# Query projection: VectorE copies each slot's result out of PSUM, and ScalarE squares the copy

## The chip, the cores and the metric

The kernel is one program that runs on all 8 cores of one Trainium2 chip. The cores do not exchange data; each computes 64 of the 512 tokens. The metric is the device time of the slowest core, in microseconds. Each core has a tensor engine (PE in the profile), a vector engine (DVE), a scalar engine (ACT), GpSimd (POOL) and a queue of DMA issues (SP). Each of them takes its own instructions in the order in which they are written, and they meet only at semaphores.

## The reference, cut to what matters

Two decoder layers, d_model 2048, sequence 512, fp32. The change touches the query path of the first one:

```
z = u @ w_in;  c_q = z[:, :512]                       # low-rank latent of the queries
q = (rmsnorm(c_q, q_norm_g) @ w_q_up).reshape(..., 16 heads, 192)
q = apply_rope_tail(rmsnorm(q, qn_g), cos, sin)       # last 64 of each head are rotated
s = q . k * scale;  mask;  softmax;  o = pr . v       # 16 heads
```

`rmsnorm(q)` needs, for each token and head, the sum of the squares of the 192 values of `q`. That sum is what the squares below compute.

## The kernel before, in words

**Tiling.** Each core has 66 rows of its own (64 tokens and 2 before them). The weights come from HBM in 176 slots, streamed by SP (L507) into raw buffers. Every slot passes through a chain of two engines before it may be used, since each fp32 product is made as three products of rounded halves: ACT writes the rounded part `w_hi` (L943, `prefetch` of the scalar block), DVE the rest `w_lo` (L1266, `prefetch` of the vector block), and PE then multiplies with both (L552 to L554). `w_hi` and `w_lo` are rings of 3 slots (`RING`). So ACT rounds slot s only when PE is done with slot s-3 (`weights_used`), DVE waits for ACT's `weights_hi`, and PE for DVE's `weights_split`.

**Stages.** ckv, cq, gate (16 slots), q (8 slots, `PAIRS`), keys, scores, values over 16 heads, then out-projection, embedding gate, convolution mixer and so on. The stage of the change is q. A slot of it is 128x1536; PE multiplies the turned latent `cqT` with it in 12 matmuls of 384 columns into bank d % 2 of PSUM (two banks in turn), which gives two heads of `q`.

**The q loops.** PE, ACT and DVE each run a loop over i = 0..7, written out by hand. In pass i ACT takes the result of slot i-1 (`take_queries`: a copy of 66x384 from PSUM to `q_raw`, L1043, then two squares of 66x192 out of PSUM, each with its sum, L1049; the second releases the bank through `dense_taken`), and then rounds slot i+2 of the stage (from i = 6 on these are the first slots of the key stage, 2048 wide). DVE in pass i writes `w_lo` of slot i+2. In pass 5 there is more: PE has turned four heads' pairs after slot 4 (`turn_queries`), ACT rounds them (L1058), DVE makes their rest (L1400), and after its `w_lo` DVE rotates the first 8 heads (`rotate_queries(0)`, L1432 to L1438, on `q_raw`). After the loop ACT takes slot 7 and rounds the turned rotary part (L1061); DVE makes its rest (L1399), rotates the other 8 heads, computes `var_q` (L1459), and both go on to the keys (L1082, L1083 on ACT, L1463 on DVE). The order on each engine is the order of the text; nothing is planned at run time.

Of the kernel before, what the change touches and what calls it, by code (L numbers as in the profile page):

```python
# [23 lines left out]
ACT = mybir.ActivationFunctionType  # L24
# [11 lines left out]
TOK = OWN + HALO  # L36
# [3 lines left out]
PAIRS = HEADS // 2  # L40
# [31 lines left out]
QCOLS = 2 * QKH  # L72
# [6 lines left out]
FIRST, WIDTH, STAGE_OF = {}, [], []  # L79
# [49 lines left out]
DENSE = {}  # L129
# [107 lines left out]
def build(nc, A, out):  # L237
    ctx = ExitStack()
    with ctx:
# [3 lines left out]
        def sem(name):  # L243
            return ctx.enter_context(nc.semaphore(name))
# [98 lines left out]
        q_raw, q_rot, kr_rot, kr_tmp = (B[n] for n in ("q_raw", "q_rot", "kr_rot", "kr_tmp"))  # L343
# [11 lines left out]
        banks = ctx.enter_context(nc.psum_tensor("banks", [P, 8, 512], F32))  # L355
        K_BANK, SUMS_BANK, S_BANK, U_BANK, IDLE_BANK, E_BANK = 4, 5, 6, 4, 4, 4
        STAT_COL = 300

        def sems(*names):
            return [sem(n) for n in names]  # L360
# [5 lines left out]
        weights_hi, weights_split, weights_used = sems("weights_hi", "weights_split", "weights_used")  # L366
# [11 lines left out]
        var_ready, root_ready, vector_step = sems("var_ready", "root_ready", "vector_step")  # L378
        kr_ready, cq_normed, q_roped, q_masked = sems("kr_ready", "cq_normed", "q_roped", "q_masked")

        e_done, dense_taken = sems("e_done", "dense_taken")
        turned, turn_hi = sems("turned", "turn_hi")
        turn_split = sems("turn_split0", "turn_split1")

# [16 lines left out]
        def col(name, n=0, width=1, rows=P):  # L401
            at = COLS[name] + n
            return cols[0:rows, at:at + width]
# [25 lines left out]
        def tile4(bank, width):  # L429
            return banks[:, bank, 0:PER * width].rearrange("p (k n) -> p k n", k=PER)  # L430
# [5 lines left out]
        def turn_bank(n):  # L436
            return 2 + n % 2
# [109 lines left out]
        def _(pe):  # L547
            def three(dst, still, moving, start, stop):

                sh, sl = still  # L550
                mh, ml = moving
                pe.matmul(dst, sh, mh, start=start, stop=False)  # L552
                pe.matmul(dst, sh, ml, start=False, stop=False)  # L553
                return pe.matmul(dst, sl, mh, start=False, stop=stop)  # L554

            def open_dense(d):

                if d >= 2:
                    pe.wait_ge(dense_taken, d - 1)
# [12 lines left out]
            for k in range(KT):  # L572
                s = FIRST["ckv"] + k // 2
# [79 lines left out]
            def turn_queries(half, part):  # L653

                pe.wait_ge(dense_taken, DENSE["q"] + (half + 1) * PAIRS // 2)
                if part:
                    pe.wait_ge(q_roped, half + 1)
                for g in range(half * GROUPS // 2, (half + 1) * GROUPS // 2):
                    n = TURN_Q[g, part]
                    open_turn(n)  # L660
                    for i in range(GROUP):
                        h = g * GROUP + i
                        src = q_rot[0:TOK, h].rearrange("p a f -> p (a f)") if part else q_raw[0:TOK, h, 0:NOPE]
                        mm = pe.transpose(banks[:, turn_bank(n), i * TOK:(i + 1) * TOK], src, ident[0:TOK, 0:TOK])
                    mm.then_inc(turned, 1)
# [3 lines left out]
            wait_turn(pe, TURN["cq"])  # L669
            for i in range(PAIRS):  # L670
                d, s = DENSE["q"] + i, FIRST["q"] + i
                open_dense(d)
                pe.wait_ge(weights_split, s + 1)
                for n in range(LT):
                    w = slice(n * QCOLS, (n + 1) * QCOLS)
                    mm = three(banks[0:TOK, d % 2, 0:QCOLS], (cqT_hi[:, n, :], cqT_lo[:, n, :]),
                               (w_hi[:, s % RING, w], w_lo[:, s % RING, w]), n == 0, n == LT - 1)
                mm.then_inc(weights_used, 1)
                if i in QUERY_TURNS_AFTER:
                    turn_queries(0, QUERY_TURNS_AFTER[i])  # L680
# [243 lines left out]
        def _(act):  # L924
# [88 lines left out]
            for j in range(CHUNKS):  # L1013
# [7 lines left out]
                for q in range(SPC):  # L1021
                    for n in GATE_TURNS_TAKEN.get((j, q), ()):
                        act.wait_ge(turned, n + 1)
                        if n == TURN["cq"]:
                            for m in range(LT):
                                ins = act.activation(cqT_hi[:, m, :], banks[:, turn_bank(n), m * TOK:(m + 1) * TOK],
                                                     ACT.Copy, scale=col("qg", m))
                        elif n == TURN["kr"]:
                            act.activation(kr_lo[ROPE:], mask[ROPE:, 0:T], ACT.Copy)
                            ins = act.activation(kr_hi[:], banks[:, turn_bank(n), :], ACT.Copy)  # L1030
                        else:
                            ins = act.activation(cT_hi[:, n, :], banks[:, turn_bank(n), :], ACT.Copy, scale=col("kvg", n))
# [5 lines left out]
                                       scale=c_scale[:, q:q + 1]).then_inc(c_normed, 1)  # L1038

            def take_queries(i):  # L1040
                s, bank = FIRST["q"] + i, (DENSE["q"] + i) % 2
                act.wait_ge(weights_used, s + 1)
                act.activation(q_raw[0:TOK, 2 * i:2 * i + 2, :].rearrange("p h f -> p (h f)"), banks[0:TOK, bank, 0:QCOLS],  # L1043
                               ACT.Copy)

                act.wait_ge(dense_taken, DENSE["q"] + i - 3)
                for h in range(2):
                    at = slice(h * QKH, (h + 1) * QKH)
                    ins = act.activation(banks[0:TOK, IDLE_BANK + i % 4, at], banks[0:TOK, bank, at], ACT.Square,  # L1049
                                         accum_out=ss_q[0:TOK, 2 * i + h:2 * i + h + 1])  # L1050
                ins.then_inc(dense_taken, 1)

# [75 lines left out]
            for p in range(STEPS):  # L1128
# [18 lines left out]
                if 0 <= p - SCORE_LAG < PAIRS:  # L1147
                    h = 2 * (p - SCORE_LAG)
# [99 lines left out]
        def _(dve):  # L1248
# [21 lines left out]
            def step(ins):  # L1270

                steps[0] += 1
                ins.then_inc(vector_step, 1)
                dve.wait_ge(vector_step, steps[0])
# [120 lines left out]
            def lo_of(n, dst_lo, src, hi, scale):  # L1395

                dve.wait_ge(turn_hi, n + 1)
                if scale is None:
                    return dve.tensor_tensor(dst_lo, src, f32(hi), ALU.subtract)  # L1399
                return dve.scalar_tensor_tensor(dst_lo, src, scale, f32(hi), ALU.mult, ALU.subtract)  # L1400

            own = slice(0, TOK)
            for j in range(CHUNKS):
# [4 lines left out]
                for q in range(SPC):  # L1408
                    for n in GATE_TURNS_TAKEN.get((j, q), ()):
                        if n == TURN["cq"]:  # L1410
                            for m in range(LT):
                                ins = lo_of(n, cqT_lo[:, m, :], banks[:, turn_bank(n), m * TOK:(m + 1) * TOK],
                                            cqT_hi[:, m, :], col("qg", m))
                        elif n == TURN["kr"]:
                            ins = lo_of(n, kr_lo[0:ROPE], banks[0:ROPE, turn_bank(n), :], kr_hi[0:ROPE], None)
                        else:
                            ins = lo_of(n, cT_lo[:, n, :], banks[:, turn_bank(n), :], cT_hi[:, n, :], col("kvg", n))
# [7 lines left out]
            def rotate_queries(half):  # L1425

                n = HEADS // 2
                hs = slice(half * n, (half + 1) * n)
                dve.wait_ge(dense_taken, DENSE["q"] + (half + 1) * PAIRS // 2)
                part, once = q_raw[own, hs, NOPE:], q_rot[own, hs, 0, :]  # L1430
                low, high = slice(0, HALF), slice(HALF, ROPE)
                dve.tensor_tensor(once[:, :, low], part[:, :, high],  # L1432
                                  q_sin[own, low].unsqueeze(1).to_broadcast([TOK, n, HALF]), ALU.mult)
                step(dve.tensor_tensor(once[:, :, high], part[:, :, low],
                                       q_sin[own, high].unsqueeze(1).to_broadcast([TOK, n, HALF]), ALU.mult))
                step(dve.tensor_tensor(part, part, q_cos[own].unsqueeze(1).to_broadcast([TOK, n, ROPE]), ALU.mult))
                step(dve.tensor_tensor(once, once, part, ALU.add))
                dve.tensor_copy(q_rot[own, hs, 1, :], once).then_inc(q_roped, 1)  # L1438

            def rest_of_queries(half, part):  # L1440
                for g in range(half * GROUPS // 2, (half + 1) * GROUPS // 2):
                    heads, n = slice(g * GROUP, (g + 1) * GROUP), TURN_Q[g, part]
                    src = tile4(turn_bank(n), TOK)
                    if part == 0:
                        lo_of(n, qn_lo[:, heads, :], src, qn_hi[:, heads, :], qk_gain[:, 0:1]).then_inc(turn_split[n % 2], 1)
                    else:

                        lo_of(n, q_both[ROPE:, heads, :], src[ROPE:], q_both[ROPE:, heads, :], None).then_inc(
                            turn_split[n % 2], 1)

            for i in range(PAIRS):
                if i - 1 in QUERY_TURNS_AFTER:
                    rest_of_queries(0, QUERY_TURNS_AFTER[i - 1])
                prefetch(FIRST["q"] + i + RING - 1)
                if i == PAIRS // 2 + 1:
                    rotate_queries(0)
            rest_of_queries(0, QUERY_TURNS_AFTER[PAIRS - 1])
            rotate_queries(1)
            dve.tensor_scalar(var_q[own], ss_q[own], QKH * EPS, None, ALU.add).then_inc(var_ready, 1)  # L1459
# [180 lines left out]
            for u in range(len(UNITS) + 2 * TAIL_LAG):  # L1640
                ended = UNITS[u - 1] if 0 < u <= len(UNITS) else (("none", 0), 0)
                if ended[1] == SPC - 1 and ended[0][0] == "conv" and ended[0][1] % KINDS == 1:
                    d = DENSE["conv"] + ended[0][1]
# [108 lines left out]
```

## Time and profile before

| what | us |
|---|---|
| time, median of 3 runs | 671.96 |
| the three runs | 671.43, 671.96, 714.25 |
| the profiled execution: span of the slowest core (core 3), the one shown | 689.4 |
| the profiled execution: spans of the eight cores | 664.2 to 689.4 |
| PE, DVE, ACT busy, share of the span of 689.4 | 92%, 77%, 70% |
| mean rate of the DMA engines | 269 GB/s |

The span runs from the first to the last instruction of a core. Of the profiled execution only the spans are recorded, not a time with what lies around them. The row of granted clock says which share of TensorE's full speed (2.4 GHz) a core had; in this execution it differs from core to core, and with it the spans.

### The profile page before, as it was taken

The page shows a single profiled execution, that of the slowest core. Times are in us where ns is not written, and L with a number is a line of the kernel's source. Part 1 is how long each engine was busy: PE and PEld are TensorE (multiplying, and loading weights), DVE is VectorE, ACT ScalarE, POOL GpSimd, SP SyncE. Part 2 cuts the span into 40 slices and gives each one's busy share as a digit, 9 for nine tenths or more (in the row PEclk, how much of TensorE's full clock was granted, in tenths as well). Part 3 has the DMA queues.
Part 4 walks back from the last instruction along what each step waited for, and adds up shares of the span by engine and source line. Part 5 has one row for each costly group of instructions (what it writes and reads, how often), then busy time and mean ns, then how long its engine had stood idle before and what let it go on. Part 6 is the DMA issues. An engine that isn't in the chain of part 4 may idle for free.

```text
span 689.4 us, 8604 instructions; the slowest of 8 cores (664.2 to 689.4 us)
## 1 busy us (share of the span) xinstructions
PE 634.3 (92%) x3364; PEld 471.9 (68%) x3364; DVE 527.9 (77%) x556; ACT 480.9 (70%) x543; POOL 46.2 (7%) x32
## 2 busy tenths in 40 slices
PE   8999999989999999999999998898998987778785
PEld 8998565668898988866666555665766664656454
DVE  4977988774545353678998997989889887978876
ACT  6866877964655454677678775868676777876685
POOL 0001100021000000010000650000000000000000
PEclk9999999986788887889999999999999999999999
DMA  8985999992101137669989999999999999999992
GB/s 251 316 287 182 278 334 327 319 338 84 62 1 64 60 123 244 213 199 311 350 277 320 318 331 325 325 344 345 342 343 316 342 341 342 345 328 335 343 344 93
DMA packets 29511, 185.11 MB, mean 269 GB/s; under 512 B 3296, under 2 KB 4192, under 8 KB 9120
## 3 DMA queue, kind: packets, MB, share of 16 engines
q1 hardware_dynamic: 29184, 184.40, 80.6%
q8 instruction: 27, 0.44, 0.3%
q10 hardware_dynamic: 288, 0.16, 0.1%
q14 instruction: 12, 0.10, 0.1%
HBM read 184.03 MB, written 0.52 MB: 268 GB/s over the span
## 4 chain that ended last, share of the span: by engine, by line
PE 63%; DVE 14%; DMA 13%; ACT 7%; issue 2%; POOL 1%; ACTq 0%; POOLq 0%; DVEq 0%
PE banks L552 16%; PE banks L554 16%; PE banks L553 16%; DVE w_lo L1266 10%; DMA w_raw<-in_w_ple 7%; ACT w_hi L943 5%; PE banks L736 4%; DMA w_raw<-in_w_e 3%; DMA w_raw<-in_w_bout 3%; PE banks L615 2%; PE banks L616 2%; PE banks L706 2%; PE banks L878 1%; PE banks L568 1%; PE banks L723 1%
## 5 line engine op out<-in xcount | busy, mean ns | idle before, releaser
L1266 DVE TENSOR_TENSOR w_lo<-w_raw,w_hi 128x2048 fp32r<-128x2048 f32 (+2 forms) x108 | 237.8, 2215 | 52.7 <-ACT w_hi L943 52.5
L943 ACT ACTIVATE w_hi<-w_raw 128x2048 fp32r<-128x2048 f32 (+2 forms) x108 | 199.7, 1853 | 59.6 <-PE banks L554 35.0
L615 PE MATMUL banks<-w_hi,u_both 128*128 128x512 f32 x192 | 81.5, 424 | 27.9 <-DVE w_lo L1266 27.4
L616 PE MATMUL banks<-w_lo,u_both 128*128 128x512 f32 x192 | 78.0, 406 | 0.0
L1266 DVE TENSOR_TENSOR w_lo<-latent_raw,w_hi 128x2048 fp32r<-128x2048 f32 x28 | 63.9, 2290 | 11.0 <-ACT w_hi L943 10.9
L615 PEld LDWEIGHTS banks<-w_hi,u_both 128*128 128x128 f32 x192 | 37.3, 194 | 46.3 <-DVE w_lo L1266 24.1
L1266 DVE TENSOR_TENSOR w_lo<-key_raw,w_hi 128x2048 fp32r<-128x2048 f32 x27 | 61.5, 2289 | 5.1 <-ACT w_hi L943 4.9
L943 ACT ACTIVATE w_hi<-key_raw 128x2048 fp32r<-128x2048 f32 x27 | 51.6, 1916 | 19.4 <-PE banks L554 7.4
L943 ACT ACTIVATE w_hi<-latent_raw 128x2048 fp32r<-128x2048 f32 x28 | 53.6, 1916 | 13.9 <-PE banks L616 5.5
L552 PE MATMUL banks<-w_hi,u_hi 128*66 128x512 f32 x128 | 50.5, 395 | 1.9 <-DVE w_lo L1266 1.9
L554 PE MATMUL banks<-w_hi,u_lo 128*66 128x512 f32 x128 | 50.3, 393 | 0.0
L553 PE MATMUL banks<-w_lo,u_hi 128*66 128x512 f32 x128 | 50.3, 393 | 0.0
L616 PEld LDWEIGHTS banks<-w_lo,u_both 128*128 128x128 f32 x192 | 37.7, 196 | 7.0
L552 PE MATMUL banks<-w_hi,x_hi 128*128 128x288 f32 x128 | 38.0, 297 | 0.0
L553 PE MATMUL banks<-w_lo,x_hi 128*128 128x288 f32 x128 | 37.8, 295 | 0.0
L554 PE MATMUL banks<-w_hi,x_lo 128*128 128x288 f32 x128 | 37.6, 294 | 0.0
L615 PE MATMUL banks<-w_hi,yc_both 128*128 128x512 f32 x64 | 28.3, 442 | 8.8 <-DVE w_lo L1266 5.8
L552 PE MATMUL banks<-w_hi,xo_hi 128*66 128x512 f32 x80 | 31.9, 399 | 0.9 <-DVE w_lo L1266 0.9
L552 PE MATMUL banks<-cT_hi,w_hi 128*128 128x512 f32 x64 | 30.3, 474 | 1.6 <-DVE w_lo L1266 1.6
L554 PE MATMUL banks<-w_hi,xo_lo 128*66 128x512 f32 x80 | 31.5, 394 | 0.0
L553 PE MATMUL banks<-w_lo,xo_hi 128*66 128x512 f32 x80 | 31.4, 392 | 0.0
L554 PE MATMUL banks<-cT_hi,w_lo 128*128 128x512 f32 x64 | 29.1, 455 | 0.0
(282 smaller groups left out, 1400.3 us busy)
## 6 DMA issues: line engine op xcount, KB each, us to landing
w_raw<-in_w_conv SPq DMA_DIRECT2D x36, 1024.0 KB, 11.4
w_raw<-in_w_gate SPq DMA_DIRECT2D x16, 1024.0 KB, 7.8
w_raw<-in_w_ple SPq DMA_DIRECT2D x15, 1024.0 KB, 23.0
latent_raw<-in_w_conv SPq DMA_DIRECT2D x14, 1024.0 KB, 11.2
key_raw<-in_w_conv SPq DMA_DIRECT2D x14, 1024.0 KB, 11.6
latent_raw<-in_w_ple SPq DMA_DIRECT2D x8, 1024.0 KB, 16.0
w_raw<-in_w_bout SPq DMA_DIRECT2D x8, 1024.0 KB, 22.9
w_raw<-in_w_aout SPq DMA_DIRECT2D x7, 1024.0 KB, 6.7
```

Source lines behind the costliest of these rows:

```text
L552: pe.matmul(dst, sh, mh, start=start, stop=False)
L553: pe.matmul(dst, sh, ml, start=False, stop=False)
L554: return pe.matmul(dst, sl, mh, start=False, stop=stop)
L568: pe.matmul(banks[:, 7, 0:P], ones[:], ones[:], start=True, stop=True)
L615: pe.matmul(dst, still[0][:, k, :], mh, start=k == 0, stop=False)
L616: mm = pe.matmul(dst, still[0][:, k, :], ml, start=False, stop=k == KT - 1)
L706: mm = pe.matmul(banks[:, SUMS_BANK, m:m + 1], squares[:, i, t * P:(t + 1) * P], ones[:, 0:1], start=True, stop=True)
L723: pe.matmul(dst, r_hi[:, i * TT + t, :], ident_r[:], start=True, stop=False)
L736: mm = pe.matmul(dst[:, 0:moving.shape[-1]], still, moving, start=m == 0, stop=m == len(products) - 1)
L878: mm = pe.matmul(banks[:, turn_bank(n), i * OWN:(i + 1) * OWN], src[:, i * P:(i + 1) * P], fold[:], start=True, stop=True)
L943: act.activation(w_hi[:, s % RING, 0:WIDTH[s]], raw_slot(s), ACT.Copy).then_inc(weights_hi, 1)
L1266: dve.tensor_tensor(w_lo[:, s % RING, 0:WIDTH[s]], raw_slot(s), f32(w_hi[:, s % RING, 0:WIDTH[s]]), ALU.subtract).then_inc(weights_split, 1)
```

## The change

In each q slot the copy out of PSUM moves from ACT to DVE, under a new semaphore `q_copied`. ACT's squares read the copy in `q_raw` (SBUF) where they read PSUM before; they still write their unused result into PSUM. PE waits for the copy where it waited for the squares, before it reuses a bank. On DVE, `copy_queries(i - 1)` stands at the head of pass i, ahead of that pass's `w_lo`; the last copy follows the loop.

```diff
@@ sems
-        e_done, dense_taken = sems("e_done", "dense_taken")
+        e_done, dense_taken, q_copied = sems("e_done", "dense_taken", "q_copied")
@@ tensor block, query loop
-                open_dense(d)
+                if i < 2:
+                    open_dense(d)
+                else:
+                    pe.wait_ge(q_copied, i - 1)
@@ scalar block
             def take_queries(i):
-                s, bank = FIRST["q"] + i, (DENSE["q"] + i) % 2
-                act.wait_ge(weights_used, s + 1)
-                act.activation(q_raw[0:TOK, 2 * i:2 * i + 2, :].rearrange("p h f -> p (h f)"), banks[0:TOK, bank, 0:QCOLS],
-                               ACT.Copy)
-
+                act.wait_ge(q_copied, i + 1)
                 act.wait_ge(dense_taken, DENSE["q"] + i - 3)
                 for h in range(2):
                     at = slice(h * QKH, (h + 1) * QKH)
-                    ins = act.activation(banks[0:TOK, IDLE_BANK + i % 4, at], banks[0:TOK, bank, at], ACT.Square,
+                    ins = act.activation(banks[0:TOK, IDLE_BANK + i % 4, at], q_raw[0:TOK, 2 * i + h, :], ACT.Square,
                                          accum_out=ss_q[0:TOK, 2 * i + h:2 * i + h + 1])
                 ins.then_inc(dense_taken, 1)
@@ vector block
+            def copy_queries(i):
+
+                dve.wait_ge(weights_used, FIRST["q"] + i + 1)
+                dve.tensor_copy(q_raw[own, 2 * i:2 * i + 2, :].rearrange("p h f -> p (h f)"),
+                                banks[own, (DENSE["q"] + i) % 2, 0:QCOLS]).then_inc(q_copied, 1)
+
             for i in range(PAIRS):
+                if i:
+                    copy_queries(i - 1)
                 if i - 1 in QUERY_TURNS_AFTER:
                     rest_of_queries(0, QUERY_TURNS_AFTER[i - 1])
                 prefetch(FIRST["q"] + i + RING - 1)
                 if i == PAIRS // 2 + 1:
                     rotate_queries(0)
+            copy_queries(PAIRS - 1)
             rest_of_queries(0, QUERY_TURNS_AFTER[PAIRS - 1])
             rotate_queries(1)
```

## Rows read from the trace of the kernel before

**Rows 1.** The page's chain that ended last, by engine, core 3.
```profile
PE 63%; DVE 14%; DMA 13%; ACT 7%; issue 2%; POOL 1%; ACTq 0%; POOLq 0%; DVEq 0%
```

**Rows 2.** Timeline of ACT, core 3: start us, us, engine, line, operation.
```profile
127.36 0.48 ACT L1043 ACTIVATE q_raw<-banks 66x384 f32<-66x384 f32 x1
...
128.07 0.32 ACT L1049 ACTIVATE banks<-banks 66x192 f32<-66x192 f32 x1
...
128.41 1.48 ACT L943 ACTIVATE w_hi<-w_raw 128x1536 fp32r<-128x1536 f32 x1
129.78 0.48 ACT L1043 ACTIVATE q_raw<-banks 66x384 f32<-66x384 f32 x1
...
133.25 0.85 ACT L1058 ACTIVATE q_all<-banks,qk_gain 128x264 fp32r<-128x264 f32 x2
133.98 1.50 ACT L943 ACTIVATE w_hi<-w_raw 128x1536 fp32r<-128x1536 f32 x1
...
136.40 1.93 ACT L943 ACTIVATE w_hi<-own_raw 128x2048 fp32r<-128x2048 f32 x1
```

**Rows 3.** Timeline of DVE, core 3, in the q loop and behind it.
```profile
122.50 1.76 DVE L1266 TENSOR_TENSOR w_lo<-w_raw,w_hi 128x1536 fp32r<-128x1536 f32 x1 [1.56 <-ACT w_hi L943]
...
129.92 1.76 DVE L1266 TENSOR_TENSOR w_lo<-w_raw,w_hi 128x1536 fp32r<-128x1536 f32 x1 [0.67 <-ACT w_hi L943]
...
135.51 1.76 DVE L1266 TENSOR_TENSOR w_lo<-w_raw,w_hi 128x1536 fp32r<-128x1536 f32 x1 [0.60 <-ACT w_hi L943]
137.18 0.41 DVE L1432 TENSOR_TENSOR q_rot<-q_raw,q_sin 66x256 f32<-66x256 f32 x1
...
139.75 2.28 DVE L1266 TENSOR_TENSOR w_lo<-own_raw,w_hi 128x2048 fp32r<-128x2048 f32 x1
141.95 2.28 DVE L1266 TENSOR_TENSOR w_lo<-w_raw,w_hi 128x2048 fp32r<-128x2048 f32 x1
...
145.08 0.42 DVE L1432 TENSOR_TENSOR q_rot<-q_raw,q_sin 66x256 f32<-66x256 f32 x1
...
149.92 0.69 DVE L1463 TENSOR_TENSOR kT<-banks,kT 128x512 fp32r<-128x512 f32 x1 [0.57 <-ACT kT L1083]
```

**Rows 4.** Timeline of PE, core 3: q slot 3 starts; two neighbours of the key stage.
```profile
129.40 0.36 PE L552 MATMUL banks<-w_hi,cqT_hi 128*66 128x384 f32 x1 [0.15 <-DVE w_lo L1266]
...
155.37 0.63 PE L552 MATMUL banks<-cT_hi,w_hi 128*128 128x512 f32 x1
...
155.79 0.63 PE L553 MATMUL banks<-cT_lo,w_hi 128*128 128x512 f32 x1
```

**Rows 5.** DVE and ACT groups by form, core 3 (xcount | busy us, mean ns).
```profile
L1359 DVE COPY c_nat<-banks 128x576 f32<-128x576 f32 x2 | 1.5, 758 | 1.3 <-PE banks L554 1.3
L1438 DVE COPY q_rot<-q_rot 66x512 f32<-66x512 f32 x2 | 0.8, 423 | 0.1
L1004 ACT ACTIVATE banks<-c_nat 128x512 f32<-128x512 f32 x4 | 2.3, 580 | 0.0
L1082 ACT ACTIVATE squares<-banks 128x512 f32<-128x512 f32 x16 | 9.6, 598 | 27.9 <-PE banks L554 27.9
```

**Rows 6.** Span and mean granted clock of cores 4 and 6.
```profile
core 4: 667.0 us, clock 0.978
...
core 6: 683.4 us, clock 0.915
```

**Rows 7.** Core 4, two lines of DVE: durations ns, first and last start us.
```profile
L1438 DVE COPY q_rot<-q_rot x2: 423/424/424, 139.1 to 147.0; 66x512 f32<-66x512 f32 x2
L1626 DVE TENSOR_TENSOR work<-sigmoid,eT x4: 419/426/427, 646.7 to 663.9; 128x256 f32<-128x256 f32 x4
```

**Rows 8.** The same two lines on core 6.
```profile
L1438 DVE COPY q_rot<-q_rot x2: 423/424/425, 151.3 to 159.2; 66x512 f32<-66x512 f32 x2
L1626 DVE TENSOR_TENSOR work<-sigmoid,eT x4: 419/425/427, 662.1 to 680.3; 128x256 f32<-128x256 f32 x4
```

## The prediction

> **What bounds the kernel now.** The first view is the page's chain of waits that ended last: PE holds 63% of it and DVE, DMA and ACT share most of the rest [rows 1]. That says no more than that the bound moves from stage to stage, so the q stage has to be read by itself, in the timelines of its engines. On ACT a slot goes: copy at 127.36, second square at 128.07, rounding of the next weights at 128.41, next copy at 129.78, with no idle time noted at any of them [rows 2]. One period is 129.78 - 127.36 = 2.42 us. DVE starts `w_lo` 0.03 us after the rounding's end (128.41 + 1.48 = 129.89, start 129.92) and sat idle 0.67 us before it [rows 2, 3]. PE starts its slot when `w_lo` comes, after a short wait of 0.15 us [rows 4]. So ACT is full, DVE and PE wait a little, and the three form a pipeline: while DVE writes `w_lo` of one slot, ACT already copies and squares the next result.
>
> **What the change takes away.** On ACT one copy a slot. A square starts 0.34 us before what follows it (128.07 to 128.41), two take 0.68; the copy's share is 128.41 - 127.36 - 0.68 = 0.37 us [rows 2]. ACT's own work per slot falls to 2.42 - 0.37 = 2.05 us.
>
> **What it adds.** On DVE eight copies of 66x384 out of PSUM. The trace has none of that width. The copy of 576 columns out of PSUM takes 758 ns [rows 5], a DVE operation of 256 columns 0.42 us [rows 3]; between them 384 columns are 0.42 + 128 x 1.06 ns = 0.55 us, and I take that. The ends are 0.42 us (512 columns, but out of SBUF) and 0.76 us (576 columns) [rows 5]: over eight copies 1.0 us less or 1.7 us more. DVE has only 0.67 us idle a slot, but that is not what matters.
>
> **What it moves: the order.** Follow the two instruction streams. In pass i DVE copies slot i-1 and then writes `w_lo` of slot i+2, which waits for ACT's rounding of slot i+2. ACT in pass i squares slot i-1, which now waits for DVE's copy, and only then rounds slot i+2. In pass i+1 DVE's next copy stands behind that `w_lo`, and ACT's next squares wait for that copy, with the next rounding queued behind them. So each engine waits for the other once in every pass, and nothing of a pass can overlap the next: copy, squares, rounding, `w_lo`, copy. Before, ACT's copy waited for PE alone, whose result was ready, and this ring did not exist. The overlap between ACT and DVE, which hid 1.67 us of DVE's work in ACT's period, is what the change gives up.
>
> One round is copy 0.55, hand-over 0.03 (as measured from ACT to DVE; I use it both ways), squares 0.68, rounding 1.48, hand-over 0.03, `w_lo` up to the start of what follows 137.18 - 135.51 = 1.67 [rows 2, 3]. The sum is 4.44 us where it was 2.42.
>
> Now the stage in order. `w_lo` of pass 0 starts at 122.50 as before [rows 3], so copy 0 starts at 124.17. Copies 1 to 4 follow at 128.61, 133.05, 137.49 and 141.93. Pass 5 has more in the ring: ACT rounds the turned heads, 133.98 - 133.25 = 0.73 [rows 2] (DVE's rest of them fits beside the weights' rounding), and DVE rotates eight heads behind its `w_lo`, 139.75 - 137.18 = 2.57 [rows 3]. Before, DVE's idle time and a ring of three slots took most of that; now copy 5 stands behind it, at 141.93 + 4.44 + 0.73 + 2.57 = 149.67. Passes 6 and 7 handle weights of 2048 columns: rounding 1.93 [rows 2], `w_lo` 141.95 - 139.75 = 2.20 [rows 3], so 4.44 + 0.45 + 0.53 = 5.42 each: copy 6 at 155.09, copy 7 at 160.51. Squares of slot 7 end at 160.51 + 0.55 + 0.03 + 0.68 = 161.77. ACT rounds the turned rotary part (0.73, taken from the like pair), DVE makes the last rest (0.03 + 0.42), and the second rotation starts at 162.95. It started at 145.08 [rows 3]. **The stage ends 17.9 us later.**
>
> What is late next is the first pass of the keys. The rest of the second key, DVE's L1463, started at 149.92, 4.84 us after the rotation [rows 3]; at the same distance it now comes at 167.8. PE may begin that key only when the turns of the last eight heads are through, which wait for the squares of slot 7, so at about 163.4 (an estimate: 162.95 plus the turns). A key is 12 matmuls of 512 columns. At the lower level of the clock, 1.2 GHz, neighbours start 155.79 - 155.37 = 0.42 us apart [rows 4], 5.1 us in all; at 2.4 GHz half of it. In the first case ACT and DVE get the key at about 169.6 (a square and a rounding, 0.5 + 0.6, later), 1.8 us behind the 167.8; in the second they lose nothing. Delay: 17.9 to 19.7 us, and I take 18.5, since PE now idles half of each q slot, which favours the slow case, though not to its end.
>
> Costed at nothing: PE's wait on `q_copied` for a bank. Slot i+2 needs copy i, which ends 0.55 us after `w_lo` of slot i+2, so PE starts half a microsecond after the weights; it then has two rounds, 8.9 us, until its own result is wanted, against a slot of some 2 us (4 at the lower clock). Cover gone, this would be 0.5 us once. Also at nothing: no DMA is moved; SP's loads wait for `weights_split`, so they come later together with `w_lo`, and the raw slots are there already, because no rounding in these rows waits for a transfer [rows 2].
>
> **Is the delay passed on to the end?** The profiled execution holds the test. Core 6 comes to the q stage late, for a reason ahead of it: the last operation of its second rotation (L1438) starts at 159.2 where core 4 of the same die has 147.0, 12.2 us later; at the last output (L1626) it is 680.3 against 663.9, 16.4 us later, and the spans are 683.4 and 667.0 [rows 6 to 8]. A delay at this place is not made up behind it. I count it once, and keep the further 4 us for the range.
>
> **Against the profiled execution** the forecast is 689.4 + 18.5 = 707.9 us of span. That execution lies 17 us above the median of 671.96; its cores 4 and 6 show why, by their clocks [rows 6]. The delay is made of ACT and DVE instructions, equally long on both cores, so it is added to the median: 672.0 + 18.5 = **690.5 us**.
>
> **A rule on the two memories.** The rows show ACT reading SBUF and writing PSUM at 580 ns for 512 columns, and reading PSUM and writing SBUF at 598 ns [rows 5]; I therefore leave the squares at 0.34 us. The Trainium skill, Perfetto Trace Analysis, section Optimizing Scalar/DVE Operations, says that an operation pays about 93 ns of access on SBUF and 51 on PSUM on ScalarE, 60 and 125 on VectorE. By it this change moves both reads to the wrong side: a square would cost 0.04 us more, 16 of them 0.7 us, and the sum would be 691.2. No row here separates source from destination.
>
> **The rivals.**
> - *The ring does not close; ACT is only relieved.* If DVE's copy never held ACT up, the period would be that of the busiest engine: ACT 2.05, DVE 1.67 + 0.47 = 2.14. Eight slots gain 0.28 us each, 2 us: 670. It speaks for it that ACT is full and DVE has 0.67 us to spare [rows 2, 3]. The point from which it decides is the order of copy and `w_lo` on DVE: the copy would have to stand ahead of the wait for ACT's rounding of the slot before, and it stands behind. Chance 0.03; this ends on the side of no change.
> - *The delay is absorbed by the transfers of the last stages.* DMA has 13% of the chain, some 90 us [rows 1]. If those transfers were limited by the rate since long before, compute that comes later would find them landed; at half of the delay, +9 us, 681. Against it stand cores 4 and 6 [rows 7, 8]: there nothing was absorbed, and loads are issued when buffers come free, so they are later too. Chance 0.10.
> - *The clock makes it worse.* PE's idle halves leave it at 1.2 GHz into the keys, beyond the one key that I counted. Two further keys would be 24 matmuls at 0.21 us more, 5 us: 695.5. For it: core 6's delay grew by 4 us [rows 7, 8]. Chance 0.12.
> - The forecast, 685 to 694: chance 0.75.
>
> **How the numbers follow.** A measurement of this kernel can tell about 2% from no change, 13.4 us, so slower begins at 685.4. Forecast and clock case lie above (0.87, less 0.01 for the lower edge), the absorbed and the relieved case within, and 0.01 is left for faster. The range from 684 to 697 takes in the copy's bounds (-1.0, +1.7), the clock of the one key (-0.6, +1.2), the further 4 us seen on core 6, and leaves out the absorbed and the relieved case.
>
> **What would show each step.** The timeline of DVE in the q stage: copies near 0.55 us, 4.4 us apart, idle about 2.2 us before each `w_lo`, released by ACT's rounding. ACT: squares preceded by some 2.3 us idle, released by DVE's copy. Between copies 4 and 5 about 7.7 us. Second rotation 18 us later than at 145.08; PE's busy digits of this stage half of what they were. I am wrong if ACT still has no idle time there, if copies come 2.4 us apart, or if the rotation is 18 us late but the last output row is not.

## The result

The changed kernel takes 691.63 us (median of 4 runs; 671.79 before on the same chip), a ratio of 1.0295 with a 95% interval of 1.0277 to 1.0312: 19.8 us slower. Forecast were 690.5 us, range 684 to 697. Measured once more on another chip (e10 below) the ratio was 1.0308 [1.0288, 1.0327].

Some executions of every kernel run at a lower granted clock and take some per cent longer; ratios and single times below leave them out, and e4, e6 and e7, which have too few others, are read by their traces alone. Traces are compared core by core, before against after mostly on core 4, whose mean clock lies between 0.965 and 0.996 in every one of them. In the profiled execution after, the eight cores lie between 686.2 and 689.7 us at clocks of 0.962 to 0.971.

The page's chain that ended last, by engine, core 6 of the changed kernel, and who waited on ACT between 120 and 165 us (us in total, times, longest):

```profile
PE 53%; DMA 17%; DVE 17%; ACT 9%; issue 3%; POOL 0%; ACTq 0%; SPq 0%; DVEq 0%
...
ACT banks L1048 <- DVE q_raw L1453: 21.9, 8, 4.9
```

Against [rows 1] the chain is poorer in PE and richer in DVE and ACT. Part of that is the clock and not the change: the core of [rows 1] had a mean clock of 0.932, this one 0.966. The second line is the result in one row: ACT's squares wait eight times for DVE's copy, 21.9 us in all. Before, no instruction of ACT in the q loop has idle time noted in front of it [rows 2].

The timeline of ACT, core 6, one pass of the q loop (start us, us):

```profile
124.49 0.33 ACT L1048 ACTIVATE banks<-q_raw 66x192 f32<-66x192 f32 x1 [2.29 <-DVE q_raw L1453]
...
124.85 0.31 ACT L1048 ACTIVATE banks<-q_raw 66x192 f32<-66x192 f32 x1
...
125.20 1.47 ACT L946 ACTIVATE w_hi<-w_raw 128x1536 fp32r<-128x1536 f32 x1
128.96 0.33 ACT L1048 ACTIVATE banks<-q_raw 66x192 f32<-66x192 f32 x1 [2.29 <-DVE q_raw L1453]
```

The timeline of DVE, core 6, over the same stage:

```profile
123.91 0.55 DVE L1453 COPY q_raw<-banks 66x384 f32<-66x384 f32 x1
126.71 1.76 DVE L1265 TENSOR_TENSOR w_lo<-w_raw,w_hi 128x1536 fp32r<-128x1536 f32 x1 [2.25 <-ACT w_hi L946]
128.38 0.55 DVE L1453 COPY q_raw<-banks 66x384 f32<-66x384 f32 x1
...
141.79 0.55 DVE L1453 COPY q_raw<-banks 66x384 f32<-66x384 f32 x1
...
149.55 0.55 DVE L1453 COPY q_raw<-banks 66x384 f32<-66x384 f32 x1
...
160.41 0.55 DVE L1453 COPY q_raw<-banks 66x384 f32<-66x384 f32 x1
...
162.91 0.42 DVE L1431 TENSOR_TENSOR q_rot<-q_raw,q_sin 66x256 f32<-66x256 f32 x1
```

Read the two side by side. The copy ends at 124.46 and ACT starts at 124.49; ACT's rounding ends at 126.67 and DVE starts at 126.71; DVE's next copy ends at 128.93 and ACT starts at 128.96. Each engine idles while the other works, 2.29 and 2.25 us in every pass. A pass takes 128.38 - 123.91 = 4.47 us; before, DVE's `w_lo` came every 2.42 us with 0.67 of idle time in it [rows 3]. Between copies 4 and 5 lie 7.76 us, where the rotation is in the ring.

On core 4 the second rotation starts at 144.75 before (the row of core 4 that answers to 145.08 in [rows 3]) and at 163.19 after. The rows of DVE on core 4, rotation and second key before, rotation after; then the last output row and the span of core 4 after:

```profile
144.75 0.42 DVE L1432 TENSOR_TENSOR q_rot<-q_raw,q_sin 66x256 f32<-66x256 f32 x1
...
150.90 0.69 DVE L1463 TENSOR_TENSOR kT<-banks,kT 128x512 fp32r<-128x512 f32 x1 [1.89 <-ACT kT L1083]
...
163.19 0.42 DVE L1431 TENSOR_TENSOR q_rot<-q_raw,q_sin 66x256 f32<-66x256 f32 x1
...
L1634 DVE TENSOR_TENSOR work<-sigmoid,eT x4: 420/424/427, 668.2 to 684.8; 128x256 f32<-128x256 f32 x4
...
core 4: 687.9 us, clock 0.965
```

That is 18.4 us at the end of the q stage, 20.9 at the last output against [rows 7] and 20.9 in the span against [rows 6].

### The profile page after: what moved, and what is told of

Its sections match the earlier page's. It is cut to its first block, busy times and chain, and to the rows that moved or that the text cites. A ratio compares the mean times of both kernels' runs of the same rounds, so it can differ in the third digit from the quotient of the medians.

```text
span 689.7 us, 8612 instructions; the slowest of 8 cores (686.2 to 689.7 us)
## 1 busy us (share of the span) xinstructions
PE 619.6 (90%) x3364; PEld 455.1 (66%) x3364; DVE 531.2 (77%) x564; ACT 479.3 (69%) x535; POOL 46.3 (7%) x32
## 4 chain that ended last, share of the span: by engine, by line
PE 53%; DMA 17%; DVE 17%; ACT 9%; issue 3%; POOL 0%; ACTq 0%; SPq 0%; DVEq 0%
PE banks L552 14%; PE banks L554 14%; PE banks L553 14%; DVE w_lo L1265 12%; ACT w_hi L946 7%; DMA w_raw<-in_w_ple 7%; DMA key_raw<-in_w_conv 6%; DMA w_raw<-in_w_bout 3%; PE banks L739 3%; PE banks L615 2%; PE banks L616 2%; PE banks L709 2%; DMA ckv_raw<-in_w_ckv 1%; PE banks L881 1%; ACT banks L1048 1%
## 5 line engine op out<-in xcount | busy, mean ns | idle before, releaser
L946 ACT ACTIVATE w_hi<-key_raw 128x2048 fp32r<-128x2048 f32 x27 | 51.6, 1916 | 18.4 <-PE banks L554 6.2
L616 PEld LDWEIGHTS banks<-w_lo,u_both 128*128 128x128 f32 x192 | 38.1, 198 | 7.2
L552 PEld LDWEIGHTS banks<-w_hi,u_hi 128*66 128x66 f32 x128 | 17.4, 136 | 16.4 <-issue 3.1
```

What stands on the lines that cost most here:

```text
L616: mm = pe.matmul(dst, still[0][:, k, :], ml, start=False, stop=k == KT - 1)
L946: act.activation(w_hi[:, s % RING, 0:WIDTH[s]], raw_slot(s), ACT.Copy).then_inc(weights_hi, 1)
```

## The experiments

The theory is the ring: DVE's copy, ACT's squares, ACT's rounding and DVE's `w_lo` follow one another in each pass, because each engine's order puts its half of the hand-over in front of what the other waits for. The rivals are that DVE's additional work is the cost, that the place from which the squares read is, and that PE's clock is. Each experiment is timed beside the kernel before on the same chip, and each diff shows the lines that matter.

### e1: ACT rounds the next weights first

```diff
             for i in range(PAIRS):          # scalar block
                 if i == 0:
                     take_gate(CHUNKS - 1)
-                else:
-                    take_queries(i - 1)
+                prefetch(FIRST["q"] + i + RING - 1)
+                if i:
+                    take_queries(i - 1)
                 if i - 1 in QUERY_TURNS_AFTER:
                     round_queries(0, QUERY_TURNS_AFTER[i - 1])
-                prefetch(FIRST["q"] + i + RING - 1)
```

On DVE the rest of the turned heads goes behind `w_lo` in pass 5 likewise.

> The changed kernel (691.6) with one thing undone in another way: ACT rounds the next weights ahead of the squares, so the rounding no longer waits for DVE's copy (DVE's rest of the turned heads goes behind w_lo in pass 5). DVE still makes all eight copies. Ring theory: the ring is open, a pass takes what the busiest engine needs, about 2.15 us; the second rotation of the q stage starts near 145.6 us, and the time is 670 to 673. Rival, DVE's added work (8 x 0.47 us on an engine that had 0.67 us idle a slot) or its reads of PSUM are the cost: most of the delay stays, 680 or more. Rival, PE's fallen clock: the same as the ring theory, since PE is busy again, so e6 has to tell that one apart.

Measured: ratio 0.9991 [0.9975, 1.0007], 672.3 to 675.1 us beside 672.7 to 674.7 of the kernel before. The timeline of DVE, core 4:

```profile
125.80 0.55 DVE L1453 COPY q_raw<-banks 66x384 f32<-66x384 f32 x1
126.46 1.76 DVE L1265 TENSOR_TENSOR w_lo<-w_raw,w_hi 128x1536 fp32r<-128x1536 f32 x1
128.14 0.55 DVE L1453 COPY q_raw<-banks 66x384 f32<-66x384 f32 x1
128.61 1.75 DVE L1265 TENSOR_TENSOR w_lo<-w_raw,w_hi 128x1536 fp32r<-128x1536 f32 x1
130.27 0.55 DVE L1453 COPY q_raw<-banks 66x384 f32<-66x384 f32 x1
...
146.05 0.42 DVE L1431 TENSOR_TENSOR q_rot<-q_raw,q_sin 66x256 f32<-66x256 f32 x1
```

All eight copies are there, 0.55 us each, and up to the first rotation passes take 2.13 to 2.34 us. The 20 us are gone with the order alone. The rival of DVE's work, 680 or more, falls. What DVE's work does cost shows at the end of the stage: the rotation starts 1.3 us later than the 144.75 before.

### e2: squares one pass later

```diff
-                pe.wait_ge(dense_taken, DENSE["q"] + (half + 1) * PAIRS // 2)     # turn_queries
+                if half:
+                    pe.wait_ge(dense_taken, DENSE["q"] + (half + 1) * PAIRS // 2)
+                else:
+                    pe.wait_ge(q_copied, PAIRS // 2)
...
-                else:                                     # scalar block
-                    take_queries(i - 1)
+                elif i > 1:
+                    take_queries(i - 2)
...
+            take_queries(PAIRS - 2)
             take_queries(PAIRS - 1)
```

> The changed kernel with ACT's squares of a slot taken one pass later (slot i-2 in pass i, both last ones behind the loop; the first turns wait for the copies alone). The order on DVE is that of the changed kernel, all copies included. Ring theory: the squares then wait for a copy that was made a pass ago, the ring spans two passes and does not bind; 671 to 674. If the cost lay in DVE's order or load: 685 or more.

Measured: ratio 1.0003 [0.9970, 1.0037], the quickest 671.9 and 672.3. DVE, core 4:

```profile
124.48 0.55 DVE L1457 COPY q_raw<-banks 66x384 f32<-66x384 f32 x1
...
126.61 0.55 DVE L1457 COPY q_raw<-banks 66x384 f32<-66x384 f32 x1
...
128.95 0.55 DVE L1457 COPY q_raw<-banks 66x384 f32<-66x384 f32 x1
```

Here the order on DVE is that of the changed kernel, word for word, and up to the first rotation DVE's copies come 2.13 to 2.34 us apart again. So it is neither DVE's order nor ACT's alone: one opening in the ring is enough, on whichever side.

### e3: the ring without the copies

```diff
                 s, bank = FIRST["q"] + i, (DENSE["q"] + i) % 2      # take_queries of the kernel before
                 act.wait_ge(weights_used, s + 1)
+                act.wait_ge(weights_split, s + RING)
```

> The kernel before with nothing moved: ACT copies and squares as before, but its copy of each q slot also waits until DVE's w_lo of the pass before is done. That closes a ring of the same kind without a copy on DVE. Ring theory: a pass is 0.37 + 0.68 + 1.48 + 0.03 + 1.76 + 0.04 = 4.36 us, two at the end 5.33, the rotation of the second half starts at about 159.7 (145.1 before), and with 2 us for the late key at the lower clock the time is 672 + 16.5 = 688. Rival, DVE's copies are the cost: there are none, so 672.

Measured: 689.2 and 689.5, beside 672.7 to 674.7 before, some 16 us more. The ratio of 1.028 (1.007 to 1.049) takes in a third run of 699.5, which makes the interval wide and the ratio larger than the 1.023 of the other two. The timeline of ACT, core 4, and one line of DVE's with first and last start:

```profile
128.13 0.49 ACT L1044 ACTIVATE q_raw<-banks 66x384 f32<-66x384 f32 x1 [1.89 <-DVE w_lo L1267]
...
132.54 0.49 ACT L1044 ACTIVATE q_raw<-banks 66x384 f32<-66x384 f32 x1 [1.88 <-DVE w_lo L1267]
...
L1433 DVE TENSOR_TENSOR q_rot<-q_raw,q_sin x2: 415/419/423, 146.3 to 159.6; 66x256 f32<-66x256 f32 x2
```

A pass is 4.41 us (4.36 expected), the second rotation starts at 159.6 (159.7 expected). Nothing moved between engines here, and most of the loss is back. That the ring is sufficient is thereby shown; e1 and e2 show that it is necessary.

### e5: the rotation out of the ring

```diff
-                prefetch(FIRST["q"] + i + RING - 1)       # vector block of the changed kernel
-                if i == PAIRS // 2 + 1:
+                if i == PAIRS // 2 + 2:
                     rotate_queries(0)
+                prefetch(FIRST["q"] + i + RING - 1)
```

> The changed kernel with DVE's first rotation moved from behind w_lo of pass 5 to between copy and w_lo of pass 6, where DVE idles 2.67 us for ACT's rounding. Ring theory with the prediction's term of 2.57 us for the rotation in the ring: it drops out, copy 5 follows copy 4 after 5.2 us in place of 7.8, time 691.6 - 2.6 = 689.0. If the rotation was hidden anyway: 691.6.

Measured: 688.8, 689.5 and 691.4, ratio 1.0241 [1.0141, 1.0340]. The interval does not separate it from the changed kernel, the trace does. DVE, core 4:

```profile
141.52 0.55 DVE L1453 COPY q_raw<-banks 66x384 f32<-66x384 f32 x1
146.72 0.55 DVE L1453 COPY q_raw<-banks 66x384 f32<-66x384 f32 x1
147.19 0.41 DVE L1431 TENSOR_TENSOR q_rot<-q_raw,q_sin 66x256 f32<-66x256 f32 x1
...
160.08 0.42 DVE L1431 TENSOR_TENSOR q_rot<-q_raw,q_sin 66x256 f32<-66x256 f32 x1
```

Copies 4 and 5 are 5.20 us apart (7.76 in the changed kernel): the first rotation now lies in DVE's wait for ACT, and 2.56 us are saved against the term of 2.57. The saving reaches the end of the stage: counted from the stage's first `w_lo`, the second rotation starts at 38.1 us here and at 40.7 in the changed kernel.

### e7: the copy made twice

```diff
+                if i > 1:
+                    dve.wait_ge(q_copied, i)
+                dve.tensor_copy(squares[own, i % 2, 0:QCOLS], banks[own, (DENSE["q"] + i) % 2, 0:QCOLS])
                 dve.tensor_copy(q_raw[own, 2 * i:2 * i + 2, :].rearrange("p h f -> p (h f)"),
```

> The changed kernel with DVE's copy of each q slot made twice, the first time into a tile that nothing reads. Ring theory: whatever lengthens one member lengthens the ring by itself, 8 x 0.47 us = 3.8, time 695.4. If DVE's idle time in a pass (2.25 us) took it up, as idle time takes up work in a pipeline: 691.6.

Measured in the trace of core 4:

```profile
124.62 0.54 DVE L1456 COPY q_raw<-banks 66x384 f32<-66x384 f32 x1
127.41 1.76 DVE L1265 TENSOR_TENSOR w_lo<-w_raw,w_hi 128x1536 fp32r<-128x1536 f32 x1 [2.25 <-ACT w_hi L946]
...
129.55 0.54 DVE L1456 COPY q_raw<-banks 66x384 f32<-66x384 f32 x1
...
166.87 0.42 DVE L1431 TENSOR_TENSOR q_rot<-q_raw,q_sin 66x256 f32<-66x256 f32 x1
```

A pass is 4.93 us in place of 4.47. DVE idles 2.25 us in it as in the changed kernel: in a ring idle time takes nothing up, and 0.46 us more work is 0.46 us more of a pass. The second rotation starts at 166.87 in place of 163.19, 3.7 us later for the 3.8 expected. At the last output 2.4 us of them are left on core 4; half of the second key's matmuls start 0.23 us apart here, where all are 0.43 apart in the changed kernel.

### e4: squares out of SBUF, nothing else

```diff
-                               ACT.Copy)                                   # kernel before, take_queries
+                               ACT.Copy).then_inc(q_copied, 1)
+                act.wait_ge(q_copied, i + 1)
...
-                    ... banks[0:TOK, bank, at], ACT.Square,
+                    ... q_raw[0:TOK, 2 * i + h, :], ACT.Square,
```

> The kernel before with one part of the change alone: ACT still copies, but squares its copy in SBUF and no longer the bank; it waits for the end of its own copy first. ACT is the bound of this stage, and each pass gains the copy's tail and a hand-over, 0.48 - 0.37 + 0.03 = 0.14 us, over eight 1.1 us: 672.9. If ACT reads SBUF more slowly than PSUM by 0.04 us a square: 0.7 us more, 673.6. If the source of the squares is what costs in the change: 680 or more.

Measured in the trace of core 4, here DVE's second rotation:

```profile
145.72 0.42 DVE L1433 TENSOR_TENSOR q_rot<-q_raw,q_sin 66x256 f32<-66x256 f32 x1
```

It starts 1.0 us later than the 144.75 before, and a pass on ACT takes 130.10 - 127.52 = 2.58 us (2.42 before). That is the 0.14 expected and 0.02 more. The source of the squares is not where 20 us went. The time itself (685.0 to 705.2 beside 672.0 to 713.0) is inconclusive.

### e6 and e8: PE kept busy

```diff
                 mm.then_inc(weights_used, 1)             # changed kernel, query loop of PE; FILL = 16
                 if i in QUERY_TURNS_AFTER:
                     turn_queries(0, QUERY_TURNS_AFTER[i])
+                for _ in range(FILL):
+                    pe.matmul(banks[:, 5, 0:256], ident_r[:], cT_hi[:, 0, 0:256], start=True, stop=True)
...
                     keys(2 * p)                           # e8 only
                 if p == 0:
+                    for _ in range(2 * FILL):
+                        pe.matmul(banks[:, 5, 0:256], ident_r[:], cT_hi[:, 0, 0:256], start=True, stop=True)
                     turn_queries(1, 0)
```

ACT's squares leave their unused results in banks 6 and 7 in turn, so that bank 5 is free. (The diff leaves out that edit, the wait of ACT that goes with it, and one wait of PE for the constants ahead of the loop.)

> The changed kernel with 16 matmuls of 256 columns that feed nothing after each q slot on PE (into a bank that is free then; ACT's squares leave their unused result in the other two banks in turn). They take 1.7 us of PE's idle time at the full clock, 3.4 at the lower. It tests the one term of the prediction that hangs on the clock. If the second key of the key stage is late because the clock is at its lower level: that key's 12 matmuls take 2.6 us in place of 5.1 and the time is 689 to 689.5. If the clock in that place does not reach the end: 691.6, or more where the added matmuls get in the way of a slot.

> As e6 (16 matmuls that feed nothing after each q slot), with 32 more between the first key and the turns of the last eight heads, where PE idled 3 us in e6 and the clock fell after it had stood at 1.00 through all q slots. If the late second key of the changed kernel (4.3 us after var_q where it is 1.8 at the full clock) comes from the clock and this gap: it comes back to about 1.8 to 2, and the time is 2 to 2.5 us below the changed kernel on the same chip. If not the gap but the key's own stage: as the changed kernel.

What they are about is a wait of PE in the changed kernel, here on core 4, between the first key and the turns of the last heads, and what comes of it on DVE:

```profile
162.96 0.79 PE L664 MATMUL banks<-ident,q_raw 66*128 66x66 f32 x5 [3.08 <-DVE q_all L1398]
...
165.77 0.16 DVE L1467 TENSOR_SCALAR var_q<-ss_q 66x16 f32<-66x16 f32 x1
...
170.25 0.69 DVE L1471 TENSOR_TENSOR kT<-banks,kT 128x512 fp32r<-128x512 f32 x1 [2.79 <-ACT kT L1082]
```

PE's wait ends with DVE's rest of the turned rotary part (L1398), 0.9 us behind the last squares.

In e6, busy time and granted clock of core 4 (us, PE, PEld, DVE, ACT, POOL, PEclk, DMA share, GB/s), PE's row behind its wait, and DVE's row of the second key:

```profile
155.00:160.00 5.00, 3.25 (x15) 2.25 (x13) 2.33 (x3) 2.61 (x5) 0.00 (x0) 1.00 0.60 185
160.00:165.00 5.00, 1.97 (x11) 1.80 (x12) 3.76 (x8) 3.24 (x10) 0.00 (x0) 0.69 0.61 180
...
163.03 1.11 PE L665 MATMUL banks<-ident,q_raw 66*128 66x66 f32 x8 [4.50 <-DVE q_all L1402]
...
170.31 0.69 DVE L1475 TENSOR_TENSOR kT<-banks,kT 128x512 fp32r<-128x512 f32 x1 [2.78 <-ACT kT L1086]
```

The clock stood at 1.00 through the whole q stage and still fell behind the first key, where PE idled; the key came as late as without the filling, 4.5 us after `var_q`. My expectation of e6 missed. PE's wait in e6 is 4.5 us long and not the 3 us named in the expectation of e8, which are those of the changed kernel; with the clock at 1.00 the first key is done sooner. In e8 the gap is filled too:

```profile
160.00:165.00 5.00, 4.37 (x34) 3.93 (x34) 3.75 (x8) 3.06 (x10) 0.00 (x0) 1.00 0.59 210
...
165.69 0.17 DVE L1473 TENSOR_SCALAR var_q<-ss_q 66x16 f32<-66x16 f32 x1
...
167.58 0.69 DVE L1477 TENSOR_TENSOR kT<-banks,kT 128x512 fp32r<-128x512 f32 x1 [0.20 <-ACT kT L1088]
```

The key comes 1.9 us after `var_q`. The ratio to the kernel before is 1.0248 [1.0228, 1.0269], 4 us below e10 on the same chip (689.7 and 689.8 against 692.9 to 694.8), where 2 to 2.5 were expected. The second key alone does not make that up; the third one does. DVE's row of the third key on core 4, before, in the changed kernel and in e8, and the granted clock of the stretch in which it is multiplied, in the same order:

```profile
159.27 0.69 DVE L1463 TENSOR_TENSOR kT<-banks,kT 128x512 fp32r<-128x512 f32 x1 [1.12 <-ACT kT L1083]
...
180.17 0.69 DVE L1471 TENSOR_TENSOR kT<-banks,kT 128x512 fp32r<-128x512 f32 x1 [2.26 <-ACT kT L1082]
...
174.49 0.68 DVE L1477 TENSOR_TENSOR kT<-banks,kT 128x512 fp32r<-128x512 f32 x1
...
155.00:160.00 5.00, 5.00 (x19) 4.00 (x19) 3.84 (x4) 1.73 (x3) 1.22 (x1) 0.83 0.23 69
...
175.00:180.00 5.00, 5.00 (x15) 3.96 (x14) 2.91 (x3) 1.59 (x3) 0.98 (x1) 0.60 0.35 88
...
170.00:175.00 5.00, 5.00 (x24) 4.20 (x25) 4.63 (x6) 3.13 (x4) 2.01 (x1) 1.00 0.09 10
```

In the changed kernel all 12 matmuls of this key start 0.43 us apart, in e8 all 0.23; before, the first six start 0.43 apart and the others 0.23. So on core 4 the clock is worth 5.7 us (180.17 against 174.49). The change added 2.5 of them: 18.4 us of delay at the rotation have become 20.9 at the third key. The rest was paid before as well, where part of the first and of the third key ran at 1.2 GHz. On this core, then, 2.5 us of the loss hang on the clock, as a consequence of PE's waits, and the 18.4 at the rotation do not.

### e10: the changed kernel again

> The changed kernel once more, unchanged, so that the others of this call stand beside it on one chip. 19.8 us above the kernel before, as first measured.

Measured: ratio 1.0308 [1.0288, 1.0327], 692.9 to 694.8 us beside 671.6 to 674.6, some 21 us more. The size repeats on a second chip; the two intervals overlap.

### e9: the copies shared, a version that beats both

```diff
+BY_DVE = 4                        # on top of e1
...
-                act.wait_ge(q_copied, i + 1)
+                bank = (DENSE["q"] + i) % 2
+                if i < BY_DVE:
+                    act.wait_ge(q_copied, i + 1)
+                else:
+                    act.wait_ge(weights_used, FIRST["q"] + i + 1)
+                    act.activation(q_raw[...], banks[0:TOK, bank, 0:QCOLS], ACT.Copy)
```

> e1's order (ACT rounds first, squares behind), with DVE copying only slots 0 to 3 and ACT copying slots 4 to 7, where DVE has the rotation and w_lo of 2048 columns. Ring theory: the ring stays open and DVE, which became the bound in e1's second half (2.7 us a pass), is relieved of 4 x 0.47 us; second rotation at about 142.7 us against 144.8 before and 146.0 in e1; 2 us below the kernel before, ratio 0.997. If ACT binds again: ratio 1.000.

The diff leaves out the other side of it: DVE copies in passes 1 to 4 only, PE waits for `q_copied` in the slots that need such a copy's bank, and ACT's squares read PSUM again in slots 4 to 7.

Measured: 0.9975 [0.9963, 0.9988], medians 671.1 and 672.8. It is faster than the kernel before by 0.25%, 1.7 us; expected were 2. DVE and ACT, core 4:

```profile
L1461 DVE COPY q_raw<-banks x4: 546/547/547, 123.9 to 130.5; 66x384 f32<-66x384 f32 x4
L1050 ACT ACTIVATE q_raw<-banks x4: 466/478/487, 133.1 to 140.6; 66x384 f32<-66x384 f32 x4
L1439 DVE TENSOR_TENSOR q_rot<-q_raw,q_sin x2: 412/417/422, 135.7 to 143.6; 66x256 f32<-66x256 f32 x2
```

The second rotation starts at 143.6 (142.7 expected, 144.75 before).

## Why the prediction held, and where it missed

**The price of a copy.** 0.55 us was taken between 0.42 and 0.76; it took 547 ns. That it fits so well is in part luck: the line was drawn between a copy out of PSUM and an operation of another kind (L1432) whose operands are in SBUF.

**The ring.** Each member is in the timeline as the prediction listed it. A pass takes 4.47 us against 4.44. The difference is ACT's pair of squares: they start 0.36 us apart and the rounding 0.35 behind, 0.71 us where 0.68 was taken [rows 2]. The Trainium skill, Perfetto Trace Analysis, section Optimizing Scalar/DVE Operations, gives ScalarE 0.04 us more access for an SBUF operand than for a PSUM one; here and in e4 a square out of SBUF takes about 0.015 us more, start to start. The direction of the rule is right here, its size less than half, and of the 0.7 us that it would have added to the sum some 0.24 are there.

**Pass 5, the long passes, the stage's end.** 7.76 us against 7.74, 5.43 against 5.42 (154.98 to 160.41 on core 6). The rotation was forecast 17.9 us late; on core 4 it is 18.4, of which 0.4 were there when the stage began (its first `w_lo` starts at 122.53, not 122.17). e5 and e7 show that the terms of the ring add one to one. One term that was costed at nothing had a wrong size: PE was to start each slot 0.5 us behind its weights, but slot 7 needs the bank of copy 5, which stands behind the rotation; on core 4 PE starts it at 150.44, 3.1 us after the weights. It still cost nothing, since the result is wanted at 160.69.

**The first keys: the reason given was wrong.** I took 0.6 us for the clock because PE idles half of each q slot. On core 4 the second key's row moved from 150.90 to 170.25, 19.35 us, 0.9 more than the rotation. e6 kept PE busy in the q slots and changed nothing; e8 filled the wait of PE behind the first key (3.1 us in the changed kernel), and the key came 2.6 us sooner after `var_q`. The wait that matters is the one that the prediction named as the start of that key, the turns behind the last squares; I did not draw the clock's fall from it. The slow case came in full: the key was put at 169.6 for it and is at 170.25; the rotation was put at 162.95 and is at 163.19. The delay is smaller than that because core 4 had paid part of it before the change: its key stood 6.15 us behind the rotation, where core 3, from which the forecast was made, had 4.84.

**Passed on to the end.** That the delay is not made up was read from cores 4 and 6, and it held: on core 4 it is 20.9 us at the third key and 20.9 at the last output. What was too small is the sum up to there. Core 4's 20.9 against 18.5 is 0.5 at the rotation (0.4 of it from ahead of the stage), 0.3 at the second key, and 1.6 between the second key and the third, which the prediction set to nothing and kept 4 us for in the range. So the mis-sized term is the clock's price on the first keys: 0.6 us was taken for the second key alone, and 2.5 us measured over the second and the third, as the rows under e8 show. The cores are not alike in this. On cores 0, 1, 4 and 5, with clocks of 0.977 to 0.989 before and 0.965 to 0.971 after, the delay is 18.3, 17.8, 18.4 and 17.2 us at the rotation, 18.7, 21.7, 20.9 and 19.8 at the third key, and 18.2, 23.1, 20.9 and 22.8 at the last output. What moves cores 0, 1 and 5 behind the third key stays open. The median moved by 19.8, 1.3 more than forecast. With delays of 18.2 to 23.1 us on single cores, a forecast that comes within 1.3 us of the median owes something to luck; what the ring itself costs, 17.9 us at the rotation, is met within 0.7 on each of the four.

**The rivals.** The open ring was built on purpose in e1 and e2. The rival's 2 us of gain did not come, the ratios are 0.9991 and 1.0003: DVE's copies take what ACT's relief gives, and e9, which gives DVE half of them, gains 1.7 us. Nothing was absorbed by the transfers: from the third key to the last output the delay of core 4 stays at 20.9 us. The clock case asked for two further keys at the lower level, 5 us. It came in part: on core 4 the third key runs at it throughout, where before its first half did, and the fourth runs at the full clock, 1.6 us in all.

## What to carry to other kernels

When work moves between two engines that take turns on the same slots, write down both instruction orders and look for a cycle: a hand-over is free only if the receiving engine has something else to do ahead of it that does not wait for the giver. Here one misplaced hand-over cost 2.0 us a pass while both engines were half idle, and swapping two statements on ACT, with the like swap on DVE in pass 5, gave it all back (e1). Idle time in a busy-share view says nothing about room for more work if it lies inside a ring.

## What the runs showed that was not expected

In the changed kernel the granted clock of core 4 was 0.96 from 130 to 135 us and 0.50 (1.2 GHz) from 135 to 140, with PE busy 2.8 and 3.1 us of each 5. The q slots at the lower level did not make a pass longer, since PE is not in the ring; copies stayed 4.47 us apart. In e6 the clock was 1.00 up to 160 us and 0.69 in the next 5; PE waited at one place, behind the first key, from 158.5 to 163.0. The second key came 2.7 us later than in e8, where that wait was filled, because what PE did next was on the path.
